# Where the pieces of nine modulation vectors are summed in a three-layer block: two a chunk late in one projection, eleven and not sixteen in the next, one more group by square blocks

## The edit

Pieces 2 to 17 stay one a step in up0; steps 16 to 20 sum two each (18 to 27) and step 21 sums piece 28. In down0 the pieces 29 to 39 are summed in eleven of the sixteen steps: 29 and 30 in steps 0 and 1, none in step 2, 31 and 32 in steps 3 and 4, none in step 5, and so on to piece 39 in step 15. Group 3 (pieces 24 to 31) is made by blocks: its sum lies in `u`, tiles 0 to 3, and its transposed blocks in tiles 4 to 7. VectorE takes group 2 at piece 26 and group 3 at piece 34. TensorE makes group 2 by rows ahead of up0 step 20, group 3 by blocks ahead of down0 step 5. Its first eight steps of down0 are written out, and the loop keeps one turn with the other eight. GpSimd's list is as it was.

```diff
--- before.py
+++ after.py
@@ -36,7 +36,9 @@
 ADA = NMOD * KD
 GROUPS = NMOD - 2
 PIECE = D
-BY_BLOCKS = [0, 1, 5, 6]
+BY_BLOCKS = [0, 1, 3, 5, 6]
+UP_PIECES = [[2 + t] if t < 2 * KD else [2 * t - 14, 2 * t - 13] if t < KF - 1 else [28] for t in range(KF)]
+DOWN_PIECES = [29 + t - (t + 1) // 3 if t % 3 < 2 else None for t in range(2 * KD)]
 DIRECT = 1
 EPS = 1e-6
 NEG = -1e30
@@ -274,10 +276,12 @@
         mask_in = gat[:, 16:20].rearrange("p a t -> p (a t)")
 
         early_sum = [toe[:].rearrange("p (a b) t -> p a (b t)", a=2), intra[:].rearrange("p (a b) c -> p a (b c)", a=2)]
-        piece_sums = [intra[:].rearrange("p a c -> p (a c)")] * 5 + [gat[:, 12:16].rearrange("p a t -> p (a t)")] * 2
+        piece_sums = [intra[:].rearrange("p a c -> p (a c)")] * 3 + [u[:, 0:4].rearrange("p k t -> p (k t)"),
+                                                                      intra[:].rearrange("p a c -> p (a c)")] + [gat[:, 12:16].rearrange("p a t -> p (a t)")] * 2
         bcum = sb("bcum", [P, 2, T])
         xqk = sb("xqk", [P, 2, 2, T])
-        pieces_turned = [toe[:].rearrange("p a t -> p (a t)")] * 2 + [gat[:, 4:8].rearrange("p a t -> p (a t)"),
+        pieces_turned = [toe[:].rearrange("p a t -> p (a t)")] * 2 + [u[:, 4:8].rearrange("p k t -> p (k t)"),
+                                                                      gat[:, 4:8].rearrange("p a t -> p (a t)"),
                                                                       xqk[:].rearrange("p a b t -> p (a b t)")]
         x_sq = [work[:, k] for k in range(4)] + [xqk[:, k // 2, k % 2] for k in range(4)]
         cross = sb("cross", [P, 4, P])
@@ -1211,7 +1215,8 @@
                 k, g = j % KD, j // KD
                 dst, w = piece_sums[g], ada_raw[:, j % 2]
                 dve.wait_ge(ada_landed[j % 2], it * (16 * RING // 2) + 16 * (j // 2 + 1))
-                if g and k == (1 if g == 1 else 0):
+                if g and k == {1: 1, 3: 2, 4: 2}.get(g, 0):
                     group_take(g - 1, it)
                 if k == 0:
                     ins = nc.vector.tensor_scalar(dst, w, c_act[:, k:k + 1], None, ALU.mult)
@@ -1260,7 +1265,8 @@
                         dve.wait_ge(silu_ready, g)
                         nc.vector.tensor_tensor(hid[:, t % 2], silu[:, t % 2], ps[:, T:2 * T], ALU.mult
                                                 ).then_inc(evacuated, 1)
-                        ada_sum(2 + t, it)
+                        for j in UP_PIECES[t]:
+                            ada_sum(j, it)
                     else:
 
                         pair = gate_up[:, t % 2]
@@ -1321,11 +1327,15 @@
                 if name:
                     clear_sums(name)
 
+                def down_piece(t):
+                    if DOWN_PIECES[t] is not None:
+                        ada_sum(DOWN_PIECES[t])
+
                 def down(t, it=0):
                     if t % 2 == 0:
                         split_ahead(n0 + t, it)
                         if i == 0:
-                            ada_sum(2 + KF + t, it)
+                            down_piece(t)
                     else:
                         m = t // 2
                         if i == 0 and t == 1:
@@ -1901,6 +1911,8 @@
                 def step(t, it=0):
                     if i == 0 and t % KD == 0 and (t or not isinstance(it, int)):
                         block_sum(t // KD - 1, it)
+                    if i == 0 and t == KF - 2 and isinstance(it, int):
+                        group_sum(2)
                     if i == 0 and t < 2 and isinstance(it, int):
                         pe.wait_ge(first_half, t + 1)
                     else:
@@ -1934,8 +1946,8 @@
                        ).then_inc(toe_psum, 1)
 
                 def down(t, it=0):
-                    if i == 0 and t == 1:
-                        group_sum(2, it)
+                    if i == 0 and t == 5 and isinstance(it, int):
+                        block_sum(2)
                     m, side = t // 2, t % 2
                     chunk_in(n0 + t, it)
                     if side == 0:
@@ -1953,7 +1965,10 @@
 
                 wide_ = 2 if i == 0 else 1
                 turns = 2 * KD // RING - (i == 5)
-                with pe.Fori(0, turns, wide_) as it:
+                if i == 0:
+                    for t in range(2 * RING):
+                        down(t)
+                with pe.Fori(2 if i == 0 else 0, turns, wide_) as it:
                     for t in range(wide_ * RING):
                         down(t, it)
                 for t in range(turns * RING, 2 * KD):
@@ -2100,7 +2115,7 @@
                 waits = KD * SPLITS.index(f"in{m}")
                 for s in range(STEPS[m]):
                     if m == 0 and s in (9, 19):
-                        block_sum(2 + s // 19)
+                        block_sum(3 + s // 19)
                     chunk_in(n0 + s)
                     bank_free(e0 + s)
                     dst = acc[(e0 + s) % 2]
```

## The computation

```
c_act = silu(c)                              # (1, 1024)
mod = c_act @ w_ada[l] + b_ada[l]            # (1, 9 * 1024)
sh1, sc1, g1, sh2, sc2, g2, sh3, sc3, g3 = jnp.split(mod, 9, axis=-1)
u = modulate(rmsnorm(h, norm_ff1), sh1, sc1)
h = h + 0.5 * g1 * swiglu(u, w_ff1_gate, w_ff1_up, w_ff1_down)   # F = 2816
u = modulate(rmsnorm(h, norm_mix), sh2, sc2)
h = h + g2 * token_mixing(u, ...)
u = modulate(rmsnorm(h, norm_ff2), sh3, sc3)
h = h + 0.5 * g3 * swiglu(u, w_ff2_gate, w_ff2_up, w_ff2_down)
```

## The kernel as it stood

| | |
|---|---|
| three runs | 1649.14, 1649.54 and 1650.02 us, median 1649.54 |
| profiled execution | 1650.94 us |
| its span, first to last instruction | 1649.3 us |
| mean granted clock of TensorE | 0.997 |
| busy: TensorE, VectorE, ScalarE, GpSimd | 1628.1, 1155.0, 799.9, 168.4 us |
| loaded from HBM | 313.04 MB, 190 GB/s over the span |

### Profiler output for the unedited kernel

One profiled execution on the slowest core, in us unless ns is written; L12 is line 12 of the kernel. 1 busy time (PEld: TensorE's weight loads), 2 busy tenths in 40 slices (PEclk: granted clock), 3 DMA queues, 4 the chain that ended last, 5 costly groups with the idle time before them and its releaser, 6 DMA issues.

```text
span 1649.3 us, 33757 instructions
## 1 busy us (share of the span) xinstructions
PE 1628.1 (99%) x13614; PEld 1588.6 (96%) x13614; DVE 1155.0 (70%) x1452; ACT 799.9 (49%) x969; POOL 168.4 (10%) x185
## 2 busy tenths in 40 slices
PE   7999999999999999999999999999999999999999
PEld 4999999999999999999999999999999999999999
DVE  6887779778766657666687866656665587776653
ACT  3544445355544455444464654445444465554432
POOL 0000114600000000000052200000000035200000
PEclk9999999999999999999999999999999999999999
DMA  9999896645676467665743566568665654456653
GB/s 320 304 320 263 246 319 216 217 159 182 183 191 185 136 191 202 187 172 157 228 135 128 150 178 183 154 178 215 193 179 151 202 184 128 129 160 192 169 159 113
DMA packets 501346, 315.63 MB, mean 191 GB/s; under 512 B 14671, under 2 KB 489530, under 8 KB 501242
## 3 DMA queue, kind: packets, MB, share of 16 engines
q1 hardware_dynamic: 491972, 282.36, 60.1%
q0 software_dynamic: 8288, 30.15, 5.3%
q10 hardware_dynamic: 982, 1.64, 0.3%
HBM read 313.04 MB, written 1.05 MB: 190 GB/s over the span
## 4 chain that ended last, share of the span: by engine, by line
PE 69%; DVE 6%; ACT 1%; issue 1%; ACTq 0%; DVEq 0%
PE accs L1731 20%; PE accs L1733 20%; PE accs L1732 19%; DVE wlo L1054 1%; PE accs L1771 1%; PE wide L1771 1%; PE wide L1769 1%; PE accs L1769 1%; PE accs L1770 1%; PE wide L1770 1%; DVE wlo L1045 1%; ACT prob L870 1%; DVE intra L1411 0%; PE wide L1998 0%; DVE st_max L1424 0%
## 5 line engine op out<-in xcount | busy, mean ns | idle before, releaser
L1731 PE MATMUL accs<-uhi_shift,whi 128*128 128x256 f32 x2304 | 651.0, 283 | 2.4 <-DVE ulo L1096 0.7
L1733 PE MATMUL accs<-uhi_shift,wlo 128*128 128x256 f32 x2304 | 646.3, 280 | 0.0
L1732 PE MATMUL accs<-ulo,whi 128*128 128x256 f32 x2304 | 643.0, 279 | 0.0
L738 ACT CAST whi<-raw 128x2048 fp32r<-128x2048 f32 (+2 forms) x294 | 499.8, 1703 | 127.5 <-PE accs L1733 64.0
L1045 DVE TENSOR_TENSOR wlo<-raw,whi 128x2048 fp32r<-128x2048 f32 (+2 forms) x249 | 496.3, 2001 | 4.1 <-ACT gat L979 3.1
L1731 PEld LDWEIGHTS accs<-uhi_shift,whi 128*128 128x128 f32 x2304 | 433.2, 188 | 10.3 <-issue 5.6
L1732 PEld LDWEIGHTS accs<-ulo,whi 128*128 128x128 f32 x2304 | 434.5, 189 | 1.5 <-issue 1.4
L1733 PEld LDWEIGHTS accs<-uhi_shift,wlo 128*128 128x128 f32 x2304 | 433.0, 188 | 0.0
L1731 PE MATMUL accs<-hhi,whi 128*128 128x256 f32 x1120 | 317.6, 284 | 0.9 <-DVE wlo L1045 0.7
L1733 PE MATMUL accs<-hhi,wlo 128*128 128x256 f32 x1120 | 315.5, 282 | 0.0
L1732 PE MATMUL accs<-hlo,whi 128*128 128x256 f32 x1088 | 307.8, 283 | 0.0
(11 more groups left out here) (349 smaller groups left out, 2190.0 us busy)
## 6 DMA issues: line engine op xcount, KB each, us to landing
raw<-in_ffn_w_in SPq DMA_DIRECT2D x176, 512.0 KB, 5.0
in_turn<-in_w_ada POOLq DMA_DIRECT2D x56, 512.0 KB, 5.9
raw<-in_w_mix_in SPq DMA_DIRECT2D x52, 512.0 KB, 4.7
raw<-in_ffn_w_out SPq DMA_DIRECT2D x64, 384.0 KB, 3.6
raw<-in_w_ff_gate SPq DMA_DIRECT2D x44, 512.0 KB, 5.7
raw<-in_w_ff_up SPq DMA_DIRECT2D x44, 512.0 KB, 7.2
raw<-in_w_in SPq DMA_DIRECT2D x40, 512.0 KB, 5.0
raw<-in_ffn_w_out SPq DMA_DIRECT2D x64, 320.0 KB, 4.1
```

Source lines behind the costliest of these rows:

```text
L738: nc.scalar.copy(whi[:, n % RING, 0:cols], raw[:, n % RING, 0:cols]).then_inc(hi_ready, 1)
L1731: mm(dst, wh, xh, start=first, stop=False)
L1732: mm(dst, wh, xl, start=False, stop=False)
L1733: return mm(dst, wl, xh, start=False, stop=last)
```

## On the chip

New time over old: 1.0022, so close to no change.

The changed kernel took 1652.66 us in the median of 14 runs (1651.41 to 1654.58), the kernel before, beside it on the same chip, 1649.51 (14 runs). The ratio is 1.0022, with a 95% interval of 1.0015 to 1.0029. So it is slower by 3.15 us, or 0.19%, and the interval lies clear of no change; the forecast was +1.1 us, 1650.6, with a range from 1646.8 to 1654.5. The profiled execution took 1653.69 us, its span 1652.0.

What follows compares the result with a forecast made beforehand. TensorE, busy 99% of the span, bounds the kernel, so only its idle, poor or low-clock time pays. The terms -4.09 + 0.26 + 3.4 + 1.7 + 0.2 + 0.4 - 0.8 give +1.1 us: 1650.6, range 1646.8 to 1654.5.

Steps and rivals of the forecast that it cites:

- Part 1: Fourth group by blocks: removes 4.09 us at down step 9, adds 0.26 of matmuls and a 3.4 wait at step 5.
- Part 2: Third group's rows moved from down step 1 to up step 20: a near tie with piece 23, +0.2 us.
- The rival of late pieces: Landings of 5.9 us make TensorE wait at up step 20 and down step 1: about 1657 us; chance 0.14.
- Part 3: Turn from up to down: VectorE's split for down step 3 ends after TensorE wants it, +0.4 us.
- Part 4: Eleven pieces in the down projection, not sixteen: less lateness at its end and the norm, -0.8 us.
- Slack in most of the down projection: VectorE and transfers have slack there, so five fewer sums of 1.28 us gain nothing except at the end.
- The clock: The fall behind down step 9 goes, 1.40 us of the 4.09; a new one behind step 5 costs 1.7.
- The threshold between 1.70 and 2.69 us of low stretch: A 1.70 us low stretch kept the clock, 2.69 lowered it; so 3.7 at down step 5 should lower it.
- Work and waits: The sum's terms apart from the clock: dense-matmul gap at down step 9 removed, small matmuls and waits elsewhere added; +0.8 us.
- The likeliest case: The gap at down step 9 is traded for one at step 5: 1650.6 us, chance 0.56.

Runs made afterwards that it cites:

- experiment 3: The kernel before with its own piece schedule and only the fourth group by blocks, asked for ahead of down step 10: 1649.51 us, ratio 0.9997.
- experiment 4: The kernel before once more, unchanged, for a second trace and each run's granted clock: 1649.67 us.
- experiment 1: The changed kernel with the fourth group's block sums asked for ahead of down step 6, not 5: 1649.17 us, ratio to the kernel before 1.0001.
- experiment 10: The changed kernel once more, unchanged, for a second trace and each run's granted clock: 1652.87 us, ratio to the kernel before 1.0019.

## Review

### Why the prediction was right, and where it was wrong

- **Part 1, the wait at step 5: right.** 3.4 forecast, 3.24 measured, released by VectorE's reduction. The argument, which needed the order of VectorE's queue and no landing time, held in both traces (3.24 and 3.23), and asking a step later or earlier moved the time by -3.5 and +5.2.
- **Part 2, the rows at up step 20: right.** 0.27 for 0.2. The landings came in the middle at 4.6 where I took 4.5; the fit of the Trainium skill (DMA: Bandwidth & Descriptors, Anatomy of one DMA), 3.2, is below the fastest of them, 3.8. The rival of late pieces stayed away. Other traces with these pieces had up to 1.0 (the one asked at step 4), so this tie can go either way.
- **Part 3, the late split for step 3: right,** 0.64 for 0.4, and VectorE's update began at 181.65 behind its own list, without waiting for TensorE. The second trace of the changed kernel has no such wait.
- **Part 4, the norm: right,** 1.38 idle before and 0.55 after, -0.83 for -0.8 (1.20 and 0.51 in the second traces). "Slack in most of the down projection" was too kind: experiment 3 shows that its end hangs on the transfers of the mixer's first chunks and on what VectorE has in step 15.
- **The clock: the step that failed.** The sum took 1.40 away at step 9 and put 1.7 in at step 5, net +0.3; by the means over runs it is some +2.1 at the most and +1.3 by the slope of experiment 4. I had read one execution as the kernel. The fall behind step 9 was missing in its second trace, so of the 4.09 us that the prediction took off for step 9, 2.5 are there in each execution and the rest in some. Taken off a median, a fall that only some runs have must not be counted whole. Nor does one put in at step 5 stand there in every run: in the second trace of the changed kernel none did. Low time rose all the same, from 5.8 to 10.0 us a run, and experiment 1 shows that most of the rise goes with the gap at step 5. How a gap brings low time that lies elsewhere in some executions isn't shown.
- The threshold between 1.70 and 2.69 us of low stretch (from the end of dense matmuls to their return), on which that step rested, doesn't exist in this form: 2.51 us kept the clock in experiment 4 and 3.41 in experiment 10, and rows with a low stretch of 1.94 were followed by a fall there, where 2.08 at the same place were followed by none in the first trace.
- **Work and waits** had +0.8 in the sum (1.1 less the 0.3 of the clock). The two pairs of traces have +1.2 and +0.3, the means over runs 1.3 to 2.1.

With +2.1 in place of +0.3, the forecast's own terms give 1649.5 + 2.9 = 1652.4, for 1652.66 measured; with +1.3 they give 1651.6, and 1.1 us stay unexplained. The likeliest case (a gap traded for another) was the right mechanism; the point fell short by the clock, and the result sits at the edge between no change and slower, which had 0.65 and 0.22. That it lies inside the range owes something to the width of the range.

What stays open: how much of the extra time is the clock, within the bounds above, and in how many runs a fall stands behind the rows of up step 20 and behind down step 5. One or two traces a kernel can't say. A version with group 2 by blocks too, which would take the rows out of the up projection, wasn't tried.

### What to carry to other kernels

Block work that VectorE does for TensorE must be asked for by the length of VectorE's queue behind the event that starts it (here 7 us behind the end of a step of 3.96), and it belongs behind the split that TensorE needs next, in a step with a hole. A third of a gap's price or more may be in the clock (here 1.3 to 2.1 of 3.4 us), which is there in some runs only: compare means of the granted clock over many runs before a fall in one trace is put into a sum. And where a middle stretch is made shorter, look at the end of the phase for the transfer or the last piece that takes the gain back.

### What the runs showed of the hardware that was not expected

The same idle gap doesn't always cost the same. A stretch without dense matmuls of 2.7 us was followed by one at 1.2 GHz in the first trace of the kernel before, and one of 2.5 at the same place by none in the second; a stretch of 3.4 us in the changed kernel likewise, once with (0.85 and 0.98 in the two stretches of 10 us) and once without (1.00). In 25 runs of the changed kernel the mean time at the lower level was 10.0 us, in 87 of the kernel before 5.8, so the amount goes with the kernel while the place changes from one execution to the next. The Trainium skill (TensorE: Matmul & The Clock Gate, Part 1: The HAM clock gate) says that the monitor behind the gate runs freely and isn't reset when a kernel starts, by which the place of a change varies from run to run. These traces agree: behind step 9 the clock fell to a mean of 0.93 and 0.90 in one of them and stayed at 1.00 in the other.

With TensorE idle for 7.2 us (asked at step 4), the clock was granted at 0.67 in 190 to 200 us and 0.81 in the next ten, against 0.85 and 0.98 in the changed kernel's first trace. It was low from 193.5 on, while TensorE still stood idle, and back at full speed by 203.8, 5.6 us after work had returned at 198.2.
